# Load stage: the first two input tiles are multiplied by thirds of their columns, between the turns of the token tiles

**Profile.** One profiled execution on the slowest core, in us unless ns is written; L12 is line 12 of the kernel. 1 busy time (PEld: TensorE's weight loads), 2 busy tenths in 40 slices (PEclk: granted clock), 3 DMA queues, 4 the chain that ended last, 5 costly groups with the idle time before them and its releaser, 6 DMA issues.

```text
span 2542.3 us, 40772 instructions
## 1 busy us (share of the span) xinstructions
PE 2374.4 (93%) x15756; PEld 2275.9 (90%) x15756; DVE 1543.2 (61%) x1843; ACT 728.0 (29%) x1314; POOL 1061.5 (42%) x707
## 2 busy tenths in 40 slices
PE   6999999989899799997899999999999999799997
PEld 6999999989889598886799999999999999598887
DVE  5788989998775222327767676766766555222323
ACT  4222323332234311224422222222222214311224
POOL 4333323212115153455455556566562225153453
PEclk9999999999999899998999999999999999899998
DMA  3222222214231332330122212111214211332331
GB/s 110 57 67 86 68 84 70 78 59 148 73 129 34 112 99 68 119 124 25 39 60 60 67 59 67 59 56 58 67 56 152 88 64 37 109 101 67 119 124 74
DMA packets 232581, 202.87 MB, mean 80 GB/s; under 512 B 11482, under 2 KB 219874, under 8 KB 232466
## 3 DMA queue, kind: packets, MB, share of 16 engines
q1 hardware_dynamic: 220464, 182.77, 22.9%
q10 hardware_dynamic: 12002, 18.50, 2.1%
HBM read 169.55 MB, written 31.67 MB: 79 GB/s over the span
## 4 chain that ended last, share of the span: by engine, by line
PE 40%; issue 14%; POOL 13%; DVE 5%; ACT 2%; DMA 0%; POOLq 0%; ACTq 0%; DVEq 0%
PE PS L267 23%; POOL w_lo L197 8%; PE PS L2091 6%; PE PS L1548 2%; PE PS L1633 2%; PE PS L1594 2%; POOL norm_ACC L343 1%; POOL odd_B L2066 1%; POOL w_raw L2073 1%; POOL w_lo L190 1%; PE PS L1602 1%; ACT a_E L1774 1%; PE PS L1573 1%; DVE a_st L1836 1%; PE PS L2642 0%
## 5 line engine op out<-in xcount | busy, mean ns | idle before, releaser
L190 POOL TENSOR_TENSOR w_lo<-w_raw,w_hi 128x512 fp32r<-128x512 f32 x276 | 416.5, 1514 | 758.1 <-ACT w_hi L184 750.5
L267 PE MATMUL PS<-h_hi,w_hi 128*128 128x364 f32 x1344 | 302.0, 333 | 15.3 <-issue 7.0
L267 PE MATMUL PS<-h_hi,w_lo 128*128 128x364 f32 x1344 | 299.9, 332 | 0.0
L267 PE MATMUL PS<-h_lo,w_hi 128*128 128x364 f32 x1344 | 299.6, 331 | 0.0
L215 POOL TENSOR_TENSOR w_hi<-w_raw,ones 128x512 fp32r<-128x512 f32 x96 | 123.7, 1288 | 343.3 <-PE PS L267 244.7
L197 POOL TENSOR_TENSOR w_lo<-odd_B,w_hi 128x512 fp32r<-128x512 f32 x128 | 181.4, 1417 | 190.8 <-ACT w_hi L2199 190.8
L267 PEld LDWEIGHTS PS<-h_hi,w_hi 128*128 128x128 f32 x1344 | 234.9, 190 | 17.6 <-issue 10.3
L267 PEld LDWEIGHTS PS<-h_hi,w_lo 128*128 128x128 f32 x1344 | 236.4, 190 | 0.0
L267 PEld LDWEIGHTS PS<-h_lo,w_hi 128*128 128x128 f32 x1344 | 236.2, 190 | 0.0
L184 ACT ACTIVATE w_hi<-w_raw 128x512 fp32r<-128x512 f32 x180 | 110.0, 628 | 367.6 <-PE PS L267 266.8
L267 PE MATMUL PS<-y_hi,w_hi 128*128 128x364 f32 x816 | 182.9, 332 | 18.5 <-DVE y_lo L1868 7.2
(11 more groups left out here) (329 smaller groups left out, 5375.3 us busy)
## 6 DMA issues: line engine op xcount, KB each, us to landing
odd_B<-in_w_in_odd SPq DMA_DIRECT2D x96, 256.0 KB, 3.0
w_raw<-in_w_in_even SPq DMA_DIRECT2D x80, 256.0 KB, 3.0
a_KV<-in_cache_mem_k SPq DMA_DIRECT2D x64, 256.0 KB, 4.5
a_KV<-in_cache_mem_v SPq DMA_DIRECT2D x64, 256.0 KB, 4.5
y_scratch<-odd_CV SPq DMA_DIRECT2D x16, 544.0 KB, 2.7
odd_YR<-y_scratch SPq DMA_DIRECT2D x8, 1088.0 KB, 5.6
w_raw<-in_w_out_even SPq DMA_DIRECT2D x32, 256.0 KB, 2.7
w_raw<-in_w_q SPq DMA_DIRECT2D x32, 256.0 KB, 2.8
```

Source lines behind the costliest of these rows:

```text
L190: c.nc.gpsimd.tensor_tensor(c.Wl[:, slot % SPLIT, :], c.Wraw[:, slot % RAW, :], c.Wh[:, slot % SPLIT, :].bitcast(F32), ALU.subtract).then_ ...
L267: mm = pe.matmul(ps[:, q, 0:PART], w, a[:, q * PART:(q + 1) * PART], start=first and n == 0, stop=last and n == 2)
```

**Timings so far.**

| | before |
|---|---|
| median of 3 runs | 2543.7 us (2543.23 to 2544.04) |
| profiled execution | 2544.06 us, its span 2542.3 us |
| TensorE busy, matmuls | 2374.4 us (93%) |
| VectorE busy | 1543.2 us (61%) |
| ScalarE busy | 728.0 us (29%) |
| GpSimd busy | 1061.5 us (42%) |
| mean granted clock of TensorE | 0.977 of full speed |

**Task.**

```python
def rmsnorm(x, g):
    xf = x.astype(jnp.float32)
    y = xf * lax.rsqrt(jnp.mean(xf * xf, axis=-1, keepdims=True) + EPS)
    return (y * g.astype(jnp.float32)).astype(x.dtype)

def even_mixer(h, ...):                       # h = rmsnorm(x, norm_mix[l])
    z = jnp.einsum('btd,de->bte', h, w_in)    # h: tokens x 1024, w_in: 1024 x 5120
    a_in, a_gate, b_val, b_glu, b_gate = jnp.split(z, ...)
    v = b_val * jax.nn.sigmoid(b_glu)
    ...
```

**Patch.** The turned tiles use four banks instead of eight: raw rows banks 6 and 7, normalised rows banks 2 and 5. Each bank is turned into again when the half of the tile before has been read from it. Tokens 0 to 363 of the two first output tiles (banks 0 and 3) are multiplied chunk by chunk behind the turns of tiles 5 to 8 and after them; tokens 364 to 727 (banks 1 and 4) follow, and tokens 728 to 1091 (banks 2 and 5) come when the last tile is done. The parameters are turned after raw tile 2, into banks 0 and 3, and copied out in VectorE's iteration 3. The high and low parts of the first four weight units are made inside the loop, by ScalarE after iterations 5 and 7 and by GpSimd after tiles 6 and 7.

```diff
+    def first_part(self, pe, q, ks, signal=False):
+        c = self.c
+        for k in ks:
+            for b in range(2):
+                s = 2 * (k // 4) + b
+                if k % 4 == 0:
+                    pe.wait_ge(self.w_split, s + 1)
+                cols = slice(P * (k % 4), P * (k % 4 + 1))
+                tokens = slice(q * PART, (q + 1) * PART)
+                out = group(c, b)[:, q, 0:PART]
+                pe.matmul(out, c.Wh[:, s, cols], c.Hh[:, k, tokens], start=k == 0, stop=False)
+                pe.matmul(out, c.Wh[:, s, cols], c.Hl[:, k, tokens], start=False, stop=False)
+                mm = pe.matmul(out, c.Wl[:, s, cols], c.Hh[:, k, tokens], start=False, stop=k == KD - 1)
+                if signal and k % 4 == 3:
+                    mm.then_inc(self.half, 2)
...
-    def turned(base, t, h):
-        return c.PS[:, base + 2 * (t % 2) + h, :].rearrange("p (k n) -> p k n", k=4)[:, :, 0:rows(t)]
+    X_BANKS, H_BANKS, PRM_BANKS = (6, 7), (2, 5), (0, 3)
+
+    def turned(banks, t, h):
+        return c.PS[:, banks[h], :].rearrange("p (k n) -> p k n", k=4)[:, :, 0:rows(t)]
...  (gpsimd, in the loop over tiles, behind the multiplication by the gain)
+            if t in (6, 7):
+                for u in (2 * t - 12, 2 * t - 11):
+                    G.low(pool, u, u)
...  (tensor; turn() calls before(h) ahead of each half)
         def turn_x(t):
+            def read(h):
+                if t and h == 0 and t % 2:
+                    pe.wait_ge(x_copied["act"], copies("act", t - 1))
+                elif t:
+                    pe.wait_ge(x_copied["dve"], copies("dve", t - 1) - (1 - h))
+
             pe.wait_ge(x_in[t], 16)
-            if t >= 2:
-                for engine in ("act", "dve"):
-                    pe.wait_ge(x_copied[engine], copies(engine, t - 2))
-            turn(t, XN[:, t, :], 0, x_turned)
+            turn(t, XN[:, t, :], X_BANKS, x_turned, read)
 
         def turn_h(t):
+            def read(h):
+                if t:
+                    pe.wait_ge(lo, 2 * t - 1 + h)
+
             pe.wait_ge(scaled, t + 1)
-            if t >= 2:
-                pe.wait_ge(lo, 2 * (t - 1))
-            turn(t, HR[:, t % 3, :], 4, h_turned)
+            turn(t, HR[:, t % 3, :], H_BANKS, h_turned, read)
...
         for t in range(tiles):
             turn_x(t)
+            if t == 2:
+                turn_prm()
             if t:
                 turn_h(t - 1)
+            if t == EARLY:                                   # EARLY = 5
+                pe.wait_ge(prm_ready, TURNED + 2)
+                pe.wait_ge(const_made, 5)
+                pe.wait_ge(lo, 6)
+            if t >= EARLY:
+                G.first_part(pe, 0, (t - EARLY,))
+        G.first_part(pe, 0, range(tiles - EARLY, 6))
         turn_h(tiles - 1)
-        pe.wait_ge(lo, 2 * (tiles - 1))
-        turn_prm()
+        G.first_part(pe, 0, range(6, KD))
+        pe.wait_ge(lo, 12)
+        G.first_part(pe, 1, range(KD))
...  (scalar)
-            if i == tiles - 1:
-                G.high(act, 0, 0)
-                G.high(act, 1, 1)
-        G.high(act, 2, 2)
-        G.high(act, 3, 3)
+            if i in (5, 7):
+                G.high(act, i - 5, i - 5)
+                G.high(act, i - 4, i - 4)
...  (vector, in the loop, behind the copies of the raw tile)
+            if i == 3:
+                dve.wait_ge(prm_ready, TURNED)
+                for h in range(2):
+                    v.tensor_copy(c.prm[:, 4 * h:4 * h + 4, :],
+                                  c.PS[:, PRM_BANKS[h], 0:4 * ROWS].rearrange("p (k n) -> p k n", k=4)).then_inc(prm_ready, 1)
...  (even stage, gpsimd: the four G.low ahead of low_rest are gone; tensor:)
-                    G.first_tiles(pe, lambda k: None, 0)
+                    G.first_part(pe, 2, range(KD), signal=True)
```

More of the change, by code:

```diff
@@ L481, in stage_load @@
     x_in = [sem(f"x_in{i}") for i in range(tiles)]
-    prm_copied = sem("prm_copied")
+    prm_ready, TURNED = sem("prm_ready"), 1
+    EARLY = 5
     x_turned, h_turned = sem("x_turned"), sem("h_turned")
@@ L532, in gpsimd, with turn @@
             nc.gpsimd.tensor_tensor(HR[0:n, t % 3, :], XN[0:n, t, :], GR[0:n, :], ALU.mult).then_inc(gained, 1)
+            if t in (6, 7):
+                for u in (2 * t - 12, 2 * t - 11):
+                    G.low(pool, u, u)
     def tensor(pe):
-        def turn(t, source, base, signal):
+        def turn(t, source, banks, signal, before):
             n = rows(t)
             for h in range(2):
+                before(h)
                 for k in range(4):
-                    mm = pe.transpose(c.PS[:, base + 2 * (t % 2) + h, k * P:k * P + n],
+                    mm = pe.transpose(c.PS[:, banks[h], k * P:k * P + n],
                                       source[0:n, (4 * h + k) * P:(4 * h + k + 1) * P], c.ident[0:n, 0:n])
@@ L559, in turn_prm @@
                 for k in range(4):
-                    mm = pe.transpose(c.PS[:, 6 + h, k * ROWS:(k + 1) * ROWS], PR[0:ROWS, (4 * h + k) * P:(4 * h + k + 1) * P],
-                                      c.ident[0:ROWS, 0:ROWS])
-                mm.then_inc(x_turned, 1)
+                    mm = pe.transpose(c.PS[:, PRM_BANKS[h], k * ROWS:(k + 1) * ROWS],
+                                      PR[0:ROWS, (4 * h + k) * P:(4 * h + k + 1) * P], c.ident[0:ROWS, 0:ROWS])
+            mm.then_inc(prm_ready, TURNED)
         pe.wait_ge(ident_made, 2)
@@ L592, in scalar @@
                 act.wait_ge(x_turned, 2 * t + 1)
-                nc.scalar.activation(columns(c.X, t, 0), turned(0, t, 0), ACT.Copy).then_inc(x_copied["act"], 1)
+                nc.scalar.activation(columns(c.X, t, 0), turned(X_BANKS, t, 0), ACT.Copy).then_inc(x_copied["act"], 1)
             t = i - LAG
@@ L597, in scalar @@
                     act.wait_ge(h_turned, 2 * t + h + 1)
-                    nc.scalar.activation(columns(c.Hh, t, h), turned(4, t, h), ACT.Copy).then_inc(hi, 1)
-            if i == tiles - 1:
-                G.high(act, 0, 0)
-                G.high(act, 1, 1)
-        G.high(act, 2, 2)
-        G.high(act, 3, 3)
+                    nc.scalar.activation(columns(c.Hh, t, h), turned(H_BANKS, t, h), ACT.Copy).then_inc(hi, 1)
+            if i in (5, 7):
+                G.high(act, i - 5, i - 5)
+                G.high(act, i - 4, i - 4)
     def vector(dve):
@@ L622, in vector @@
                     dve.wait_ge(x_turned, 2 * i + h + 1)
-                    v.tensor_copy(columns(c.X, i, h), turned(0, i, h)).then_inc(x_copied["dve"], 1)
+                    v.tensor_copy(columns(c.X, i, h), turned(X_BANKS, i, h)).then_inc(x_copied["dve"], 1)
+            if i == 3:
[3 more added lines that the diff above has]
+                                  c.PS[:, PRM_BANKS[h], 0:4 * ROWS].rearrange("p (k n) -> p k n", k=4)).then_inc(prm_ready, 1)
             t = i - LAG
@@ L627, in vector, with wait_parameters @@
                     dve.wait_ge(hi, 2 * t + h + 1)
-                    v.tensor_tensor(columns(c.Hl, t, h), turned(4, t, h), columns(c.Hh, t, h).bitcast(F32),
+                    v.tensor_tensor(columns(c.Hl, t, h), turned(H_BANKS, t, h), columns(c.Hh, t, h).bitcast(F32),
                                     ALU.subtract).then_inc(lo, 1)
[L630 to L633, removed]
     c.wait_first_input = wait_ready
-    c.wait_parameters = lambda e: e.wait_ge(prm_copied, 2)
+    def wait_parameters(e):
+        e.wait_ge(x_copied["act"], copies("act", tiles - 1))
+        e.wait_ge(x_copied["dve"], copies("dve", tiles - 1))
+    c.wait_parameters = wait_parameters
     return Stage(sync, gpsimd, tensor, scalar, vector)
@@ L811, in gpsimd @@
     def gpsimd(pool):
-        for u in range(SPLIT):
-            G.low(pool, u, u)
         G.low_rest(pool, 0, UNITS)
```

**After the run.** Change in run time: +0.28%.

The kernel became slower: 2550.42 us (median of 9 runs, 2546.57 to 2556.31) against 2543.7 us (9 runs, 2541.74 to 2546.38), a ratio of 1.0028 with a 95% interval of 1.0018 to 1.0039. The profiled execution took 2552.38 us, its span is 2550.6 us.

A forecast was written before the change was run, and what follows sets the result against it. VectorE was taken to pace the load loop up to 45 us, then TensorE alone the first product for 24.8 us. A gain of 8 us against losses of 7 to 8 us gave 2544.5 us, range 2539.5 to 2549.

The forecast's parts named there:

- the ring of waits: In the load loop, TensorE's turns and VectorE's copies and low parts wait for one another, 3.6 to 3.8 us a tile.
- VectorE paces the loop: Load loop up to 45 us: VectorE is busy for 9.89 of 10 us, TensorE for only 4.96.
- the first eviction passes every shift on to the end: After the first two input tiles: everything behind waits for their eviction, so a shift there reaches the end nearly whole.
- About 36 matmuls fit into the loop: Load loop: of 96 matmuls that could move forward, at most about 36 (6 us) fit in.
- The lost banks make a ring of waits, for 2 to 3 us: Load loop: the normalised rows lose their second pair of banks, which costs 2 to 3 us.
- the ring's steady period: Load loop with one pair for normalised rows: 3.6 to 3.8 us a tile, against about 3.3 before.
- The six-matmul groups stand in the ring, for 4 us: Load loop from tile 5 on: six matmuls, 1 us, per tile lengthen the loop instead of filling idle time, 4 us.
- the 1 us allowed: Load loop: weight splits ahead of GpSimd's last gain cost up to 1 us.
- The sum: Whole kernel: 7 to 8 us of cost against 8 us of gain, so no change that matters, 2544.5 us.
- The clock: Start of the first two input tiles' product: the lower granted clock may give back some 2 us.

**Why the prediction was wrong.**

The main cause of the slowdown is the lost second pair of banks for the normalised rows. With that pair alone given back, all else of the change in place, the kernel took 2539.28 us, 0.9981 times the kernel before (interval 0.9971 to 0.999), where the change as made took 2550.42 us, 1.0028 times (1.0018 to 1.0039). The first eviction, at which ScalarE takes the first finished products out of PSUM, moved from 76.4 to 65.2 us; it was at 69.8 us before the change. The loss of the pair costs 11.2 us there, more than the early matmuls bring. The prediction had seen the ring of waits that the loss makes; the step that failed is its price, 2 to 3 us for the banks and 4 us for the matmuls that stand in the ring.

- *VectorE paces the loop, the first eviction passes every shift on to the end.* Right. VectorE was busy for 9.89 of 10 us before; the eviction came 6.6 us later and the median rose by 6.7 us.
- *About 36 matmuls fit into the loop, and with the lower clock at the start of the product some 8 us are saved.* Right in size, in part by luck: from the turn of the last tile to the eviction it takes 18.4 us instead of 26.9, 8.5 us less. Of these, 7.0 are the matmuls and their clock (17.8 us from the first of them to the eviction instead of 24.8); 1.5 come from the parameters' turn, which no longer stands ahead of them and was not in the sum.
- *The lost banks make a ring of waits, for 2 to 3 us.* The ring was right, its price was the term of the sum that failed. With the lost pair as the only edit of the kernel before, the first eviction came 4.1 us later and the kernel took 2548.84 us (ratio 1.002, 1.001 to 1.003). The price was taken from the ring's steady period, 3.6 to 3.8 us a tile against 3.3, and that period about held: in that kernel a tile took 3.5 to 3.7 us between tiles 2 and 6, against 3.2. (One of its terms was misread: a raw turn of about 0.7 us is that of the last tile, of 64 rows; a full tile's takes 1.04 us in the trace before.) What was left out are the two ends. One pair lets tile 1 be turned only when the low part of tile 0 is made, which VectorE does two iterations later; TensorE turned tile 1 7.6 us after tile 0 instead of 3.6, and VectorE, which paces the loop, made the low part of tile 1 1.8 us later than before. At the end VectorE waited another 1.5 us for the high parts of the last two tiles, and its last low part ended 4.4 us later. The price also grows with what else stands in the ring. From the turn of the first tile to that of the last, the pair cost 4.2 us in the kernel before (32.2 against 28.0), 7.3 with the rest of the change but all matmuls behind the loop (35.8 against 28.4), and 11.5 with the whole change (41.0 against 29.5). Why it is 7.3 and not 4.2 is not settled: the raw rows' second pair is gone there too, and in that one-pair kernel the granted clock was 0.62 between 20 and 35 us.
- *The six-matmul groups stand in the ring, for 4 us.* The mechanism was right, the size was 6.9 us: from tile 4 to tile 8 it takes 22.2 us with the groups and 15.3 without, in the ring of one pair. With two pairs the same groups add 1.7 us (16.2 against 14.5), because the raw turn behind them is then done while VectorE still has other work. Four groups of 1 us were priced, at full clock. Six stand ahead of the last tile's turn, and the first two ran at half the clock, about 0.30 us a matmul instead of 0.17. Behind tile 4 the first group waited for weight splits too, 0.7 us in all, within the 1 us allowed.
- *What the groups do on balance.* They do help: with all of them behind the loop, and still one pair, the kernel took 2555.13 us (ratio 1.004, 1.0026 to 1.0053), no faster than the change. From tile 4 to the eviction they are worth 2.2 us with one pair (40.6 against 42.8); the two evictions lie 4.3 us apart, but 2.1 of that stand ahead of tile 4, where the code is the same. With two pairs they are worth 7.2 us at the eviction (65.2 against 72.3).
- *The sum.* 7 to 8 us of cost against 8 us of gain was forecast, 2544.5 us with an upper end of 2549; the sum itself comes to 2542.7 to 2543.7 us. The loop cost 15.1 us up to the last tile: 2.1 at the first tile, 4.5 up to tile 4, 8.5 from there to tile 8. 15.1 less the 8.5 us gained behind the last tile is the 6.6 us seen.
- *The clock.* The prediction left the loop's clock at its full level and allowed 2 us for the product. TensorE was granted 0.87 of full speed between 30 and 40 us and 0.62 between 40 and 50, and the ring leaves it idle in every tile. With useless turns put into these waits the clock was full from 30 us on and the eviction came at 73.6 us; 2.9 of the 6.6 us go with it in the traces. The ring stayed: tiles 4 to 8 took 19.4 us at the full clock, against 22.2 with the change and 13.7 before it. That kernel took 2546.74 us, and its interval (0.9996 to 1.0016) ends only just below that of the change, so the clock's share in the median is known to a few us and no better. Up to tile 4 the useless turns did not raise the clock (0.83 between 20 and 30 us in both), so its share there stays open.

The first 2.1 us, by which tile 0 is late, are the lost second pair of the raw rows, which the sum had at nothing: raw tile 1, turned ahead of normalised tile 0, waits until ScalarE has copied raw tile 0 out and is turned at 15.25 us instead of 13.15. With the normalised rows' pair back, tile 2 was turned at 23.3 us, as before (23.2), so this is made up within two tiles. What the raw rows' pair costs later, in the ring of one pair, is open: it was not given back by itself.

The Trainium skill, "Perfetto Trace Analysis", section "Optimization Strategy", says that the same gap repeated on an engine which should be saturated can mean that there isn't enough buffer space in PSUM for the next tile. This trace agrees: VectorE's idle time ahead of each raw copy, 10.6 us in seven waits, was gone when the pair of banks was given back.

**What to carry to other kernels.**

When buffers are taken from a pipeline to make room for work that fills idle time, take the lag between an item's writing and its last reading from the trace, here two iterations of the slowest engine, and follow what it does to that engine at the start, in each round and at the end, not in the steady round alone. In the ring that is left, what is put between the stages adds most of its time: here 6.9 us, against 1.7 with two pairs of banks. Look for the buffers that the new work needs only later: banks 1 and 4 stood empty throughout the loop, and lending them to the odd tiles turned a loss of 0.28% into a gain of 0.19%.

**What the runs showed of the hardware beside this.**

VectorE's scaling of one tile takes 0.75 us, or up to 2.76 us when GpSimd multiplies another tile by the gain at the same time. From the timeline of the kernel after, GpSimd's two gains, a scaling beside them, and a scaling with GpSimd idle:

```profile
13.19 4.67 POOL L552 TENSOR_TENSOR h_rows<-x_rows,gain_rows 128x1024 f32<-128x1024 f32 x2 [0.91 <-DMA x_rows<-in_x_prompt]
...
15.65 2.76 DVE L657 TENSOR_SCALAR h_rows<-h_rows,x_rstd 128x1024 f32<-128x1024 f32 x1 [0.83 <-POOL h_rows L552]
...
23.86 0.75 DVE L657 TENSOR_SCALAR h_rows<-h_rows,x_rstd 128x1024 f32<-128x1024 f32 x1
```

The scaling ends at 18.41 us, 0.55 us behind GpSimd's end at 17.86, as if most of it had been done only then. The Trainium skill, "SBUF — State Buffer", section "Terms", tells of a pair of ports that the two engines share, held by one of them for a whole instruction while the other blocks; the trace agrees with 2.76 against 0.75 us. The median of the nine scalings is 1.42 us before the change and 0.754 us after it, so the slower loop gave VectorE some time back, and that softened the loss a little.
